# The order of the seven products in the first step of a fast matrix product

## The chip, the cores and the metric

The kernel runs on one core of one Trainium2 chip. The metric is the device time of one launch in microseconds (us). The engines are TensorE (PE in the rows; PEld is its weight load), VectorE (DVE), ScalarE (ACT), GpSimd (POOL) and SyncE (SP), which issues the transfers. Each runs its own program in order and waits for the others by semaphores.

## The reference

Two layers of a streaming encoder run for a prompt of 512 frames and 8 x 16 frames of running streams, 640 tokens together, width 1024. Three attention branches are mixed and added; what matters here is the end of each layer:

```
x = x + (ga * ya + gb * yb + gc * yc) @ p['w_o']
h2 = _rms(x, p['norm_ffn'])
gt, up = jnp.split(h2 @ p['w_ffn_in'], 2, axis=-1)      # D_FF = 2816
x = x + (jax.nn.silu(gt) * up) @ p['w_ffn_out']
```

## The kernel before

Every matrix product is done in three float32r passes: each operand is split into a high part (`..._hi`) and the rest (`..._lo`), and the passes hi x hi, hi x lo and lo x hi are added in PSUM. ScalarE makes the high parts (a copy, L1494), VectorE the rest (a subtraction: L2487 for the operands told of here).

The feed-forward input, 22 column pairs (a gate column and an up column of 128 features each), is taken one pair a step, in three groups of 8, 8 and 6 (`FF_GROUPS`); each group is followed by its rows of the output matrix (L902). The first two steps of a layer are plain: 8 blocks of the inner dimension, three passes, for both columns (`FF_PLAIN`; L1413 and L960). The other 20 (`FAST`) do the 2 x 2 x 2 block product with seven products instead of eight. `s` counts them; the change concerns `s == 0` alone, once in each of the two layers. I call it the first fast step.

**TensorE in a fast step** (L1448 to L1466). For each `i` of 0 to 6 it does `product(c, i, bank, i < 4)`: four blocks of the inner dimension, three matmuls of 128 x 128 by 320 columns each (L1433, L1434, L1435), so 12 matmuls a product. The bank is the step's first bank plus (0, 1, 2, 3, 0, 2, 3)[i]. Products 0 to 3 start banks 0 to 3 of the step; product 4 is added onto what product 0 left in bank 0, products 5 and 6 onto banks 2 and 3. In front of a product it waits

- for `lo_made`, VectorE's count of operand remainders in the order 0 to 6;
- in the first fast step before products 1, 2, 3 and 5 for `th_split`, the split sums of the activations;
- before product 4 for `first_out`: ScalarE has copied product 0 out of bank 0 into `sg`;
- before product 5 for the second, before product 6 for the third addition of VectorE (`part_made`), which have read banks 2 and 3.

The right-hand operands in the rows are `h_hi`, `h_lo` for products 0, 4 and 6 and `th_hi`, `th_lo` for 1, 2, 3 and 5.

**ScalarE**, after the plain steps: `operand_hi` 5 and 6 of the first fast step, `plain_hi(1)` (`act_hi<-ff_act`, which waits for VectorE's product `plain_act(1)` of the second plain step), then the fast steps (L1889 to L1909). In each: the copy `sg<-ps` that gives `first_out` (it waits for product 0), the high parts of operands 0 to 3 of the next step, each as soon as this step's product with that number has read the buffer, then for i = 4 the SiLU of half the gate column (L1902, `silu_half`), then operands 4, 5 and 6, and last the SiLU of the other half (L1908).

**VectorE** (L2547 to L2581): operand remainder 0 of the next step; addition 1 (`part<-sg,ps`, bank 1), remainder 1; addition 2, remainder 2; addition 3, remainder 3; remainder 4; addition 4 (after product 5), the multiplication with the SiLU (L2101); remainder 5; addition 5 (after product 6), remainder 6; the second multiplication and the split of the result (L2497, L2499).

**GpSimd** makes the sums of weight blocks for the operands two fast steps on (L1997 to L2004); from the second step on the first three wait for operand remainder 3 of the step before, and the fourth for remainder 6.

**SyncE** loads the weight chunks (L833), a chunk as soon as the remainders and sums that read its buffer are made.

All waits for the end of a product go over one counter, `w_used`, to which TensorE adds one a product; `BASE[c]` is its value at the start of the step of chunk c.

Of the kernel before, what the change touches and what calls it, by code (L numbers as in the profile page):

```python
# [67 lines left out]
PRODUCTS = 7  # L68
STEPS, ROWS, MADE, BASE = [], [], {_c: _c + 1 for _c in range(C_FF)}, {}
# [17 lines left out]
FAST = [_c for _steps in STEPS for _c in _steps][FF_PLAIN:]  # L87
SUMS = 4
OPERANDS = ((0, 0, 0), (2, 0, 0), (3, 0, 0), (1, 0, 0), (0, 0, 512), (0, 1, 512), (4, 0, 0))


AHEAD = (0, 1, C_FF, C_FF + 1)
# [190 lines left out]
def build_program(nc, io):  # L283
    ctx = ExitStack()
    with ctx:
# [574 lines left out]
        def _(pe):  # L860
# [23 lines left out]
            for L in range(DEPTH):  # L884
# [487 lines left out]
                for n in range(KD):  # L1372
                    c = C_OUTS + n
# [65 lines left out]
                for q, nk in enumerate(FF_GROUPS):  # L1439
                    added = 2 * TT * (q + 1)  # L1440
                    own_wait(pe, pe_tick)
                    for j, c in enumerate(STEPS[q]):
                        jg = j0 + j
                        if jg == 0:
                            continue
                        if c not in FAST:
                            for u, used in ((0, silu_ready), (1, act_ready)):
                                pe.wait_ge(lo_made.sem, lo_made.at(L, MADE[c + u]))  # L1448
                                pe.wait_ge(used.sem, used.at(L, jg - 1))
                                pe.wait_ge(h_copied.sem, h_copied.at(L, 2 * (TT - T_COPIED)))  # L1450
                                column_tile((q + 3 + 2 * (j % 2) + u) % 4, c + u, 0, KD, h_pair).then_inc(w_used.sem, 1)
                            continue
                        s = FAST.index(c)
                        pe.wait_ge(silu_ready.sem, silu_ready.at(L, jg - 1))
                        pe.wait_ge(act_ready.sem, act_ready.at(L, jg - 1))
                        for i in range(PRODUCTS):
                            bank = (bank_base(q, j) + (0, 1, 2, 3, 0, 2, 3)[i]) % 8
                            if q and j < 2 and i < 4:
                                pe.wait_ge(x_added.sem, x_added.at(L, added - 7 + 4 * j + i))
                            if s == 0 and i in (1, 2, 3, 5):  # L1460
                                pe.wait_ge(th_split.sem, th_split.at(L, {1: 1, 2: 2, 3: 3, 5: 4}[i]))
                            if i == 4:
                                pe.wait_ge(first_out.sem, first_out.at(L, s + 1))
                            if i > 4:
                                pe.wait_ge(part_made.sem, part_made.at(L, 5 * s + i - 3))
                            product(c, i, bank, i < 4)  # L1466
                    j0 += nk

                    def act_bank_free(n):
                        if n == 0:  # L1470
                            pe.wait_ge(act_ready.sem, act_ready.at(L, j0 - 1))
                        if n == 4:
                            pe.wait_ge(silu_ready.sem, silu_ready.at(L, j0))
                            pe.wait_ge(part_made.sem, part_made.at(L, 5 * (FAST.index(STEPS[q][-1]) + 1)))
                        if n >= 8:
                            pe.wait_ge(x_added.sem, x_added.at(L, added + n - 7))

                    for og in range(2):
                        for k in range(nk // 2):
                            if og == 0 and k == nk // 2 - 1:  # L1480
                                pe.wait_ge(act_ready.sem, act_ready.at(L, j0))
                                own_wait(pe, pe_tick)
                            if q == len(FF_GROUPS) - 1 and og and k == nk // 2 - 2:
                                last_two(ROWS[q][-2], 512, act_pair, 2 * k, first_bank(q) + TT,
                                         lambda: norm_transposes(0, 0, L + 1) if L + 1 < DEPTH else None)
                                break
                            row_chunk(ROWS[q][nk // 2 * og + k], 512, act_pair, 2 * k, k == 0, k == nk // 2 - 1,
                                      first_bank(q) + TT * og, lambda t: act_bank_free(TT * og + t))
# [3 lines left out]
        def _(act):  # L1492
# [6 lines left out]
            for L in range(DEPTH):  # L1499
# [390 lines left out]
                for q, nk in enumerate(FF_GROUPS):  # L1890
                    for j, c in enumerate(STEPS[q]):
# [2 lines left out]
                        s, jg, bank = FAST.index(c), sum(FF_GROUPS[:q]) + j, bank_base(q, j)  # L1894
                        for i in range(PRODUCTS):
                            if i == 0:
                                act.wait_ge(w_used.sem, w_used.at(L, BASE[c] + 1))
                                act.wait_ge(act_ready.sem, act_ready.at(L, jg - 1))
                                copy(sg[:, jg % 2, HALF:NTOK], ps[:, bank % 8, 0:HALF]).then_inc(first_out.sem, 1)
                            if i == 4:  # L1900
                                act.wait_ge(w_used.sem, w_used.at(L, BASE[c] + 5))
                                act.activation(sg[:, jg % 2, 0:HALF], ps[:, bank % 8, 0:HALF], ACT.Silu).then_inc(silu_half.sem, 1)  # L1902
                            if j + 1 < nk:
                                operand_hi(c + 2, i, BASE[c] + i + 1)
                            elif i == 4:
                                row_hi(ROWS[q][0], BASE[c] + 5)
                        act.wait_ge(part_made.sem, part_made.at(L, 5 * s + 5))
# [101 lines left out]
        def _(dve):  # L2009
# [9 lines left out]
            for L in range(DEPTH):  # L2019
# [528 lines left out]
                for q, nk in enumerate(FF_GROUPS):  # L2548
                    for j, c in enumerate(STEPS[q]):
# [3 lines left out]
                        at = lambda n: ps[:, (bank + n) % 8, 0:HALF]  # L2553

                        def summed(dst, a, n, used):
                            dve.wait_ge(w_used.sem, w_used.at(L, BASE[c] + used))
                            return dve.tensor_tensor(dst, a, at(n), ALU.add).then_inc(part_made.sem, 1)

                        for i in range(PRODUCTS):
                            if i == 1:  # L2560
                                dve.wait_ge(first_out.sem, first_out.at(L, s + 1))
                                summed(part[:, 0, :], sg[:, jg % 2, second], 1, 2)
                                dve.drain()
                            if i == 2:
                                summed(part[:, 1, :], part[:, 0, :], 2, 3)
                                dve.drain()
                            if i == 3:
                                summed(part[:, 1, :], part[:, 1, :], 3, 4)
                            if i == 5:
                                summed(part[:, 2, :], part[:, 0, :], 2, 6)  # L2570
                                dve.wait_ge(silu_half.sem, silu_half.at(L, s + 1))
                                dve.drain()
                                mul(ff_act[:, first], sg[:, jg % 2, first], part[:, 2, :])
                            if i == 6:
                                summed(part[:, 0, :], part[:, 0, :], 3, PRODUCTS)
                            if j + 1 < nk:
                                operand_lo(c + 2, i)
                            elif i == 4:
# [153 lines left out]
```

## Time and profile before

| what | value |
|---|---|
| device time, median of three runs | 2118.14 us |
| lowest and highest of the three | 2117.05, 2118.57 us |
| span of the profiled execution | 2115.1 us |
| TensorE busy in it | 2088.8 us, 99% of the span |
| VectorE, ScalarE, GpSimd busy | 66%, 46%, 19% |
| transfers | 207.84 MB, mean 98 GB/s |

The span goes from the first to the last instruction of the profiled execution; the device time of a run also holds what lies around it, 3.0 us by the median. The profiled execution's device time is not listed apart from the runs. A matmul's end is modelled in the trace: one of 320 columns is shown 0.31 us long, while the next starts 0.147 us after it, so "idle" in front of a TensorE row is about 0.16 us shorter than the delay of its start. Starts are what the argument goes by.

### The profile page before, as it was taken

The page shows a single profiled execution, that of the slowest core. Times are in us where ns is not written, and L with a number is a line of the kernel's source. Part 1 is how long each engine was busy: PE and PEld are TensorE (multiplying, and loading weights), DVE is VectorE, ACT ScalarE, POOL GpSimd, SP SyncE. Part 2 cuts the span into 40 slices and gives each one's busy share as a digit, 9 for nine tenths or more (in the row PEclk, how much of TensorE's full clock was granted, in tenths as well). Part 3 has the DMA queues.
Part 4 walks back from the last instruction along what each step waited for, and adds up shares of the span by engine and source line. Part 5 has one row for each costly group of instructions (what it writes and reads, how often), then busy time and mean ns, then how long its engine had stood idle before and what let it go on. Part 6 is the DMA issues. An engine that isn't in the chain of part 4 may idle for free.

```text
span 2115.1 us, 36960 instructions
## 1 busy us (share of the span) xinstructions
PE 2088.8 (99%) x13616; PEld 1878.8 (89%) x13616; DVE 1393.8 (66%) x2839; ACT 964.3 (46%) x2054; POOL 395.3 (19%) x287
## 2 busy tenths in 40 slices
PE   9999999999999999999999999999999999999999
PEld 8998878888979989989899987788899899899897
DVE  4467876646749838739445778766476696496493
ACT  4336676566335314324232467665663353243241
POOL 1120030300014214224011200203000152241230
PEclk9999999999999999999999999999999999999999
DMA  6234234132322222222232332241413212122222
GB/s 221 76 111 126 71 102 137 61 136 91 131 79 88 83 80 90 81 80 80 79 139 77 111 116 89 81 139 63 172 64 133 93 68 90 70 90 81 80 90 80
DMA packets 90682, 207.84 MB, mean 98 GB/s; under 512 B 20676, under 2 KB 46920, under 8 KB 90184
## 3 DMA queue, kind: packets, MB, share of 16 engines
q1 hardware_dynamic: 90504, 205.48, 28.8%
q8 instruction: 110, 1.80, 0.3%
q14 instruction: 68, 0.56, 0.1%
HBM read 181.50 MB, written 23.95 MB: 97 GB/s over the span
## 4 chain that ended last, share of the span: by engine, by line
PE 90%; DVE 4%; ACT 3%; issue 1%; DVEq 1%; POOL 1%; DMA 0%; SPq 0%; ACTq 0%
PE ps L902 28%; PE ps L948 15%; PE ps L1433 8%; PE ps L1435 8%; PE ps L1434 8%; PE ps L960 7%; PE ps L1124 2%; PE ps L1144 2%; PE ps L1020 2%; PE ps L1065 1%; PE ps L1238 1%; PE ps L1039 1%; PE ps L1413 1%; PE ps L1203 1%; POOL rsq L1974 1%
## 5 line engine op out<-in xcount | busy, mean ns | idle before, releaser
L1494 ACT ACTIVATE w_hi<-raw 128x1024 fp32r<-128x1024 f32 (+4 forms) x172 | 171.2, 998 | 399.5 <-PE ps L902 369.3
L2029 DVE TENSOR_TENSOR w_lo<-raw,w_hi 128x1024 fp32r<-128x1024 f32 (+4 forms) x124 | 139.1, 1123 | 180.1 <-ACT w_hi L1494 176.1
L948 PE MATMUL ps<-h_hi,w_hi 128*128 128x320 f32 x768 | 246.1, 320 | 0.0
L948 PE MATMUL ps<-h_hi,w_lo 128*128 128x320 f32 x768 | 237.2, 309 | 0.0
L948 PE MATMUL ps<-h_lo,w_hi 128*128 128x320 f32 x768 | 237.2, 309 | 0.0
L1433 PE MATMUL ps<-th_hi,op_hi 128*128 128x320 f32 x640 | 197.8, 309 | 4.0 <-issue 4.0
L1974 POOL TENSOR_TENSOR rsq<-ssq,mhalf 128x12 f32<-128x12 f32 (+3 forms) x56 | 117.1, 2092 | 443.1 <-DVE ssq L2107 383.2
L1435 PE MATMUL ps<-th_hi,op_lo 128*128 128x320 f32 x640 | 197.9, 309 | 0.0
L1434 PE MATMUL ps<-th_lo,op_hi 128*128 128x320 f32 x640 | 197.7, 309 | 0.0
L902 PE MATMUL ps<-w_hi,act_hi 128*128 128x512 f32 x440 | 174.5, 396 | 0.0
L902 PE MATMUL ps<-w_lo,act_hi 128*128 128x512 f32 x440 | 174.4, 396 | 0.0
L902 PE MATMUL ps<-w_hi,act_lo 128*128 128x512 f32 x440 | 174.4, 396 | 0.0
L1494 ACT ACTIVATE op_hi<-w_sums 128x512 fp32r<-128x512 f32 x160 | 100.2, 631 | 143.4 <-PE ps L1435 118.3
L2492 DVE TENSOR_TENSOR w_lo<-raw,w_hi 128x1024 fp32r<-128x1024 f32 x48 | 59.8, 1249 | 158.0 <-ACT w_hi L1494 158.0
L948 PEld LDWEIGHTS ps<-h_hi,w_hi 128*128 128x128 f32 x768 | 144.4, 188 | 5.1 <-issue 4.1
L1434 PE MATMUL ps<-h_lo,op_hi 128*128 128x320 f32 x480 | 148.4, 309 | 0.0
L1433 PE MATMUL ps<-h_hi,op_hi 128*128 128x320 f32 x480 | 148.3, 309 | 0.0
L1435 PE MATMUL ps<-h_hi,op_lo 128*128 128x320 f32 x480 | 148.2, 309 | 0.0
L902 PE MATMUL ps<-w_hi,h_hi 128*128 128x384 f32 (+3 forms) x440 | 146.4, 333 | 0.3 <-DVE w_lo L2029 0.3
L902 PE MATMUL ps<-w_lo,h_hi 128*128 128x384 f32 (+3 forms) x440 | 146.2, 332 | 0.0
L902 PE MATMUL ps<-w_hi,h_lo 128*128 128x384 f32 (+3 forms) x440 | 145.9, 332 | 0.0
L1997 POOL TENSOR_TENSOR w_sums<-raw 128x512 f32<-128x512 f32 x40 | 63.9, 1598 | 438.4 <-DMA raw<-in_weights 215.5
(376 smaller groups left out, 5401.7 us busy)
## 6 DMA issues: line engine op xcount, KB each, us to landing
raw<-in_weights SPq DMA_DIRECT2D x212, 512.0 KB, 3.3
gates<-gst SPq DMA_DIRECT2D x72, 160.0 KB, 1.8
g<-gates SPq DMA_DIRECT2D x12, 960.0 KB, 6.3
raw<-in_weights SPq DMA_DIRECT2D x24, 384.0 KB, 2.9
ktb<-in_cache_fox_kt SPq DMA_DIRECT2D x16, 384.0 KB, 4.2
vc<-in_cache_fox_v SPq DMA_DIRECT2D x16, 384.0 KB, 3.7
x_sb<-in_x_prompt SPq DMA_DIRECT2D x8, 512.0 KB, 5.1
out_y_prompt<-x_sb SPq DMA_DIRECT2D x8, 512.0 KB, 3.4
```

The source lines that it names most:

```text
L902: mm = pe.matmul(ps[:, bank % 8, 0:width], x_pair[x][:, k0 + kk, t * P:(t + 1) * P], w[:, kk * width:(kk + 1) * width], start=first and kk ...
L948: mm = pe.matmul(ps[:, 5, 0:HALF], w[:, kk * P:(kk + 1) * P], h_pair[x][:, kk, half * HALF:(half + 1) * HALF], start=kk == 0 and n == 0, s ...
L960: mm = pe.matmul(ps[:, 2 * pair + half, 0:HALF], w[:, (w0 + kk) * P:(w0 + kk + 1) * P], x_pair[x][:, kk, half * HALF:(half + 1) * HALF], s ...
L1020: last = pe.transpose(ps[0:cols, bank, n * P:n * P + rows], src, cst("ident", 0, rows, rows))
L1433: pe.matmul(ps[:, bank, 0:HALF], op_hi[i][:, a], x_hi, start=first and kk == 0, stop=False, skip_group_check=not first)
L1434: pe.matmul(ps[:, bank, 0:HALF], op_hi[i][:, a], x_lo, start=False, stop=False, skip_group_check=not first)
L1435: mm = pe.matmul(ps[:, bank, 0:HALF], op_lo[i][:, a], x_hi, start=False, stop=kk == 3, skip_group_check=not first)
L1494: return act.activation(dst, src, ACT.Copy, scale=scale)
L1974: pool.tensor_tensor(rsq[:, n % RSLOT, 0:width], ssq[:, n % RSLOT, 0:width], mhalf[:, 0:width], ALU.pow).then_inc(sq_root.sem, 1)
L1997: pool.tensor_tensor(w_sums[:, 0, :], up_first(c), up_second(c), ALU.add).then_inc(sums_made.sem, 1)
L2029: dve.tensor_tensor(low[:, 0:width], raw[raw_slot(c)][:, 0:width], high[:, 0:width].bitcast(F32), ALU.subtract).then_inc(lo_made.sem, 1)
L2492: dve.tensor_tensor(w_lo[c % 2][:, :], raw[raw_slot(c)][:, :], w_hi[c % 2][:, :].bitcast(F32), ALU.subtract).then_inc(lo_made.sem, 1)
```

## The change

In the first fast step of each layer TensorE takes the products in the order 0, 4, 1, 2, 3, 5, 6. Banks, operands and the `first` flag stay with a product's number. `taken(c, i)` tells the others at which value of `w_used` product i is done, so that in the first fast step they wait for: 1 (product 0), 3, 4, 5 (products 1, 2, 3), 2 (product 4), 6 and 7 (products 5, 6). ScalarE's, VectorE's, GpSimd's and SyncE's instructions stay in the order in which they were.

```diff
--- before.py
+++ after.py
@@ -87,6 +87,13 @@
 FAST = [_c for _steps in STEPS for _c in _steps][FF_PLAIN:]
 SUMS = 4
 OPERANDS = ((0, 0, 0), (2, 0, 0), (3, 0, 0), (1, 0, 0), (0, 0, 512), (0, 1, 512), (4, 0, 0))
+
+
+FIRST_ORDER = (0, 4, 1, 2, 3, 5, 6)
+
+
+def taken(c, i):
+    return BASE[c] + (FIRST_ORDER.index(i) if c == FAST[0] else i) + 1
 
 
 AHEAD = (0, 1, C_FF, C_FF + 1)
@@ -1453,7 +1460,7 @@
                         s = FAST.index(c)
                         pe.wait_ge(silu_ready.sem, silu_ready.at(L, jg - 1))
                         pe.wait_ge(act_ready.sem, act_ready.at(L, jg - 1))
-                        for i in range(PRODUCTS):
+                        for i in FIRST_ORDER if s == 0 else range(PRODUCTS):
                             bank = (bank_base(q, j) + (0, 1, 2, 3, 0, 2, 3)[i]) % 8
                             if q and j < 2 and i < 4:
                                 pe.wait_ge(x_added.sem, x_added.at(L, added - 7 + 4 * j + i))
@@ -1894,14 +1901,14 @@
                         s, jg, bank = FAST.index(c), sum(FF_GROUPS[:q]) + j, bank_base(q, j)
                         for i in range(PRODUCTS):
                             if i == 0:
-                                act.wait_ge(w_used.sem, w_used.at(L, BASE[c] + 1))
+                                act.wait_ge(w_used.sem, w_used.at(L, taken(c, 0)))
                                 act.wait_ge(act_ready.sem, act_ready.at(L, jg - 1))
                                 copy(sg[:, jg % 2, HALF:NTOK], ps[:, bank % 8, 0:HALF]).then_inc(first_out.sem, 1)
                             if i == 4:
-                                act.wait_ge(w_used.sem, w_used.at(L, BASE[c] + 5))
+                                act.wait_ge(w_used.sem, w_used.at(L, taken(c, 4)))
                                 act.activation(sg[:, jg % 2, 0:HALF], ps[:, bank % 8, 0:HALF], ACT.Silu).then_inc(silu_half.sem, 1)
                             if j + 1 < nk:
-                                operand_hi(c + 2, i, BASE[c] + i + 1)
+                                operand_hi(c + 2, i, taken(c, i))
                             elif i == 4:
                                 row_hi(ROWS[q][0], BASE[c] + 5)
                         act.wait_ge(part_made.sem, part_made.at(L, 5 * s + 5))
@@ -2553,26 +2560,26 @@
                         at = lambda n: ps[:, (bank + n) % 8, 0:HALF]
 
                         def summed(dst, a, n, used):
-                            dve.wait_ge(w_used.sem, w_used.at(L, BASE[c] + used))
+                            dve.wait_ge(w_used.sem, w_used.at(L, taken(c, used)))
                             return dve.tensor_tensor(dst, a, at(n), ALU.add).then_inc(part_made.sem, 1)
 
                         for i in range(PRODUCTS):
                             if i == 1:
                                 dve.wait_ge(first_out.sem, first_out.at(L, s + 1))
-                                summed(part[:, 0, :], sg[:, jg % 2, second], 1, 2)
+                                summed(part[:, 0, :], sg[:, jg % 2, second], 1, 1)
                                 dve.drain()
                             if i == 2:
-                                summed(part[:, 1, :], part[:, 0, :], 2, 3)
+                                summed(part[:, 1, :], part[:, 0, :], 2, 2)
                                 dve.drain()
                             if i == 3:
-                                summed(part[:, 1, :], part[:, 1, :], 3, 4)
+                                summed(part[:, 1, :], part[:, 1, :], 3, 3)
                             if i == 5:
-                                summed(part[:, 2, :], part[:, 0, :], 2, 6)
+                                summed(part[:, 2, :], part[:, 0, :], 2, 5)
                                 dve.wait_ge(silu_half.sem, silu_half.at(L, s + 1))
                                 dve.drain()
                                 mul(ff_act[:, first], sg[:, jg % 2, first], part[:, 2, :])
                             if i == 6:
-                                summed(part[:, 0, :], part[:, 0, :], 3, PRODUCTS)
+                                summed(part[:, 0, :], part[:, 0, :], 3, 6)
                             if j + 1 < nk:
                                 operand_lo(c + 2, i)
                             elif i == 4:
```

TensorE's program where product 0 ends in the first layer. `h_hi_49,op_hi0_98` is product 0; `op_hi1` and `op_hi4` are the operands of products 1 and 4; the semaphores that an instruction waits for stand in brackets. Before:

```order
L1433 MATMUL ps<-h_hi_49,op_hi0_98 128x320
L1434 MATMUL ps<-h_lo_50,op_hi0_98 128x320
L1435 MATMUL ps<-h_hi_49,op_lo0_101 128x320
L1433 MATMUL ps<-th_hi_94,op_hi1_99 128x320 [waits lo_made,th_split]
L1434 MATMUL ps<-th_lo_95,op_hi1_99 128x320
L1435 MATMUL ps<-th_hi_94,op_lo1_102 128x320
```

And in the changed kernel, whose lines of `product` are numbered seven higher:

```order
L1440 MATMUL ps<-h_hi_49,op_hi0_98 128x320
L1441 MATMUL ps<-h_lo_50,op_hi0_98 128x320
L1442 MATMUL ps<-h_hi_49,op_lo0_101 128x320
L1440 MATMUL ps<-h_hi_49,op_hi4_106 128x320 [waits lo_made,first_out]
L1441 MATMUL ps<-h_lo_50,op_hi4_106 128x320
L1442 MATMUL ps<-h_hi_49,op_lo4_107 128x320
```

Product 4, with its wait for `first_out`, now stands right behind product 0.

The same program in front of product 5, the fifth and the sixth product of the step. Before:

```order
L1433 MATMUL ps<-h_hi_49,op_hi4_106 128x320
L1434 MATMUL ps<-h_lo_50,op_hi4_106 128x320
L1435 MATMUL ps<-h_hi_49,op_lo4_107 128x320
L1433 MATMUL ps<-th_hi_94,op_hi5_108 128x320 [waits lo_made,part_made,th_split]
L1434 MATMUL ps<-th_lo_95,op_hi5_108 128x320
L1435 MATMUL ps<-th_hi_94,op_lo5_109 128x320
```

And in the changed kernel:

```order
L1440 MATMUL ps<-th_hi_94,op_hi3_104 128x320
L1441 MATMUL ps<-th_lo_95,op_hi3_104 128x320
L1442 MATMUL ps<-th_hi_94,op_lo3_105 128x320
L1440 MATMUL ps<-th_hi_94,op_hi5_108 128x320 [waits lo_made,part_made,th_split]
L1441 MATMUL ps<-th_lo_95,op_hi5_108 128x320
L1442 MATMUL ps<-th_hi_94,op_lo5_109 128x320
```

Product 3, not 4, now ends in front of product 5, which keeps its place and its waits.

## Rows read from the trace of the kernel before

**Rows 1.** The page: span and the chain that ended last, by engine

```profile
span 2115.1 us, 36960 instructions
...
PE 90%; DVE 4%; ACT 3%; issue 1%; DVEq 1%; POOL 1%; DMA 0%; SPq 0%; ACTq 0%
```

**Rows 2.** TensorE's waits, whole span: line, releaser, us in total, times, longest

```profile
PE ps L1433 <- issue: 4.0, 2, 2.2
PE ps L865 <- DMA norm_row<-in_norms: 2.6, 1, 2.6
```

**Rows 3.** Timeline, first layer, TensorE: start, us, engine, line, operation, [idle before, releaser]

```profile
661.39 0.31 PE L1433 MATMUL ps<-th_hi,op_hi 128*128 128x320 f32 x1
...
666.68 0.31 PE L1433 MATMUL ps<-h_hi,op_hi 128*128 128x320 f32 x1
...
670.36 0.38 PE L1433 MATMUL ps<-th_hi,op_hi 128*128 128x320 f32 x1 [1.76 <-issue]
...
672.20 0.31 PE L1433 MATMUL ps<-h_hi,op_hi 128*128 128x320 f32 x1
```

**Rows 4.** Timeline, first layer, first fast step, ScalarE

```profile
662.73 0.74 ACT L1494 ACTIVATE act_hi<-ff_act 128x640 fp32r<-128x640 f32 x1 [1.69 <-DVE ff_act L2101]
663.38 0.42 ACT L1494 ACTIVATE sg<-ps 128x320 f32<-128x320 f32 x1
...
666.32 1.25 ACT L1494 ACTIVATE op_hi<-w_sums 128x512 fp32r<-128x512 f32 x2 [1.07 <-POOL w_sums L2001]
668.63 0.44 ACT L1902 ACTIVATE sg<-ps 128x320 f32<-128x320 f32 x1 [1.06 <-PE ps L1435]
```

**Rows 5.** Timeline, first layer, first fast step, VectorE

```profile
659.64 0.68 DVE L2487 TENSOR_TENSOR op_lo<-raw,op_hi 128x512 fp32r<-128x512 f32 x1
...
669.78 0.48 DVE L2557 TENSOR_TENSOR part<-part,ps 128x320 f32<-128x320 f32 x1
...
670.96 0.48 DVE L2557 TENSOR_TENSOR part<-part,ps 128x320 f32<-128x320 f32 x1
671.36 0.68 DVE L2487 TENSOR_TENSOR op_lo<-w_sums,op_hi 128x512 fp32r<-128x512 f32 x1
671.96 0.68 DVE L2487 TENSOR_TENSOR op_lo<-raw,op_hi 128x512 fp32r<-128x512 f32 x1
...
674.08 1.78 DVE L2487 TENSOR_TENSOR op_lo<-raw,op_hi 128x512 fp32r<-128x512 f32 x1
```

**Rows 6.** Timeline, second layer, TensorE

```profile
1709.32 0.31 PE L1433 MATMUL ps<-th_hi,op_hi 128*128 128x320 f32 x1
...
1718.75 0.38 PE L1433 MATMUL ps<-th_hi,op_hi 128*128 128x320 f32 x1 [2.23 <-issue]
...
1720.59 0.31 PE L1433 MATMUL ps<-h_hi,op_hi 128*128 128x320 f32 x1
```

**Rows 7.** Timeline, second layer, ScalarE

```profile
1711.79 0.42 ACT L1494 ACTIVATE sg<-ps 128x320 f32<-128x320 f32 x1
```

**Rows 8.** Timeline, second layer, VectorE

```profile
1718.17 0.48 DVE L2557 TENSOR_TENSOR part<-part,ps 128x320 f32<-128x320 f32 x1
...
1719.35 0.48 DVE L2557 TENSOR_TENSOR part<-part,ps 128x320 f32<-128x320 f32 x1
```

**Rows 9.** Timeline, first layer, second fast step: product 5 on TensorE

```profile
682.76 0.31 PE L1433 MATMUL ps<-th_hi,op_hi 128*128 128x320 f32 x1
```

**Rows 10.** Timeline, first layer, VectorE: addition 2 of the second and the fifth fast step

```profile
682.08 0.48 DVE L2557 TENSOR_TENSOR part<-part,ps 128x320 f32<-128x320 f32 x1
...
718.96 0.48 DVE L2557 TENSOR_TENSOR part<-part,ps 128x320 f32<-128x320 f32 x1
```

**Rows 11.** Timeline, first layer, GpSimd: first weight sum two steps on

```profile
672.21 1.59 POOL L1997 TENSOR_TENSOR w_sums<-raw 128x512 f32<-128x512 f32 x1 [4.08 <-DVE op_lo L2487]
```

**Rows 12.** Stretches: bounds, us, busy (x) PE, PEld, DVE, ACT, POOL, PEclk, DMA, GB/s

```profile
1716.00:1719.00 3.00, 0.77 (x6) 0.54 (x5) 2.82 (x5) 0.96 (x2) 0.53 (x1) 1.00 0.00 0
1719.00:1723.00 4.00, 4.00 (x29) 4.00 (x29) 3.91 (x7) 1.03 (x2) 2.24 (x2) 1.00 0.22 60
```

## The prediction

> **What bounds the kernel now.** I read the page first. TensorE makes up 90% of the chain that ended last over a span of 2115.1 us [rows 1], so any delay of TensorE's program that isn't made up for elsewhere counts one to one. Then the list of TensorE's waits, to see what there is to win. Its largest entry is the place of the change: 4.0 us in two waits at L1433, one a layer [rows 2]. "issue" means that the profile names no releaser; the timeline has to show it. TensorE's timeline of the first layer has one hole, in front of product 5 of the first fast step, whose first matmul starts at 670.36 [rows 3]. VectorE's second addition, which frees that bank, starts at 669.78 and takes 0.48, so it ends at 670.26 [rows 5], 0.10 before the restart. In the second layer the addition ends at 1718.17 + 0.48 = 1718.65 [rows 8], and product 5 starts 0.10 later, at 1718.75 [rows 6]. So the hole is a wait for addition 2, and a handoff between engines costs 0.10 here.
>
> **The pace of TensorE.** Products 1, 2 and 3 take 666.68 - 661.39 = 5.29, so 1.763 a product [rows 3]. The first product after a hole takes 672.20 - 670.36 = 1.84, 0.08 more. How much is lost now: product 5 could have started at 666.68 + 1.76 = 668.44 and starts at 670.36, 1.92 late, and 2.00 with the slow restart. In the second layer product 1 starts at 1709.32, so four products later product 5 could have started at 1709.32 + 7.05 = 1716.37; it starts at 1718.75 [rows 6], 2.38 late, 2.46 with the restart. 4.46 in all is the most that the order can win.
>
> **What the change removes.** Between product 0 and product 5 there are still four products. Product 5 waits for addition 2, and VectorE comes to addition 2 at 669.78 after a row of work that doesn't hang on TensorE. With the new order addition 2 also needs product 2, now one place later. If TensorE ran without a hole it would be done early enough; with the hole found below it is done at about 669.4, still before 669.78. So addition 2 stays where it is. Reordering alone thus can't shorten the step: product 5 can't start before 670.36 in either order.
>
> **What it adds.** Product 4 is put onto bank 0, and bank 0 is free only when ScalarE has copied product 0 out. That copy starts at 663.38 and takes 0.42 [rows 4]. Is it early enough? Product 0 ends (the next product starts) at 661.39 [rows 3]. The copy doesn't stand ready at that time: it is queued behind `act_hi<-ff_act` at 662.73, which had waited 1.69 for VectorE's multiplication of the second plain step [rows 4]. Nothing of that comes earlier by the change. Before, products 1 to 3 covered this; now product 4 waits. Its other wait, operand 4, is met: that remainder is made at 659.64 + 0.68 = 660.32 [rows 5].
>
> First layer: the copy ends at 663.80, product 4 starts at 663.90 instead of 661.39. The new hole is 2.51, and 2.59 with the restart.
> Then 1.84 for product 4 and 5.29 for products 1 to 3: product 5 could start at 671.03. Its bank is free at 670.26 and the sums are made, so it starts at 671.03 with no hole. Product 6 starts at 672.79, against 672.20 before [rows 3]: +0.59.
> Second layer: the copy ends at 1711.79 + 0.42 = 1712.21 [rows 7]; product 4 starts at 1712.31 instead of 1709.32, a hole of 2.99. Product 5 starts at 1719.44 (free since 1718.65), product 6 at 1721.20 against 1720.59 [rows 6]: +0.61.
> Together +1.20: the old hole (4.46) goes, a longer one (5.66) comes.
>
> **What lies behind TensorE.** ScalarE makes operand 3 of the next step when product 3 is done. Before, it did so together with operand 2 in the pair that starts at 666.32 [rows 4]. Now product 3's last matmul starts at 671.03 - 0.15 = 670.88 and, shown 0.31 long [rows 3], is done at 671.19. VectorE's addition 3 moves from 670.96 to about 671.22, ScalarE's operand 3 starts there too and takes 0.63 (half of 1.25), so remainder 3 starts at about 671.88 instead of 671.36, +0.52 [rows 5]. ScalarE then does the SiLU (0.44) and operand 4 (0.63), each starting 0.09 before the shown end of the one in front, as 662.73 + 0.74 against 663.38 [rows 4]: 671.76, 672.11, done at 672.74. Remainder 4 starts at about 672.76 instead of 671.96, +0.8 [rows 5]. Before, the SiLU stood at 668.63 and hid all that [rows 4]. VectorE thus leaves the step up to 0.8 late while TensorE leaves it 0.59 late. In the second fast step addition 2 ends at 682.56 [rows 10] and product 5 starts at 682.76 [rows 9]: a slack of 0.20, of which the handoff takes 0.10. With VectorE +0.8 product 5 could start at 683.46, by TensorE's own pace at 683.35. So 0 to 0.11 a layer is added there. Afterwards it does not grow: three rounds of VectorE take 718.96 - 682.08 = 36.88, 12.29 each [rows 10], seven products take 12.34, so VectorE gains 0.05 a step.
>
> At one point the lag could be smaller. GpSimd's first weight sum starts at 672.21, released by remainder 3 [rows 11], so it comes 0.52 later, not 0.8. The subtraction at 674.08 takes 1.78, one beside an idle GpSimd 0.68 [rows 5]. By these rows VectorE is slow while GpSimd runs, and with 0.3 less of common time it might win 0.1 to 0.2 back. The Trainium skill (GPSIMD Engine Reference, "8. Key points") states that GpSimd shares its SBUF interfaces with VectorE and gets in the way of instructions with two SBUF inputs; by that rule VectorE leaves the step nearer +0.6 and the second step adds nothing, so +1.20 instead of +1.42.
>
> The sum: +1.20 at least and +1.42 at most by these rows; I take +1.3, between them, since the 0.8 follows from the queue and what is won beside GpSimd is not measured. These two waits are TensorE's largest entry, and the next is one for a transfer at the start of the program [rows 2], so nothing I can see gives the delay back. The span goes from 2115.1 to 2116.4, and the median of the runs, 3.0 above the span, from 2118.14 to 2119.4.
>
> **The rivals.**
> A, the order pays: the new wait isn't there, because ScalarE's copy comes earlier, and addition 2 too. For it speaks that the largest wait of the kernel stands here. Against it: the copy starts at 663.38 behind a wait for VectorE, and VectorE's addition 2 doesn't hang on TensorE. It would give up to -4.46: 2113.7. This is the one case that is faster by more than 0.2%, and only just.
> B, the delay is given back, for instance by an engine that now reaches a shared point in better order: within the +1.3, so 2118.1. For it: with 90% of the chain on TensorE the other tenth is elsewhere [rows 1], and a wait there could shrink. Against: a wait shrinks only where what is waited for doesn't itself hang on TensorE, and the one such wait shown is at the start, ahead of the change [rows 2].
> C, slower by more than 0.2%: the hole costs clock. TensorE ran at the full granted clock (1.00) through the hole of 2.38 and after it [rows 12]. The new holes are 2.51 and 2.99, longer than either. If the clock fell to its lower level, 1.2 GHz, a product, 1.763 at the full clock, would take 1.763 longer. It decides from 2.9 us of extra, so from one product at the lower clock in both layers. With two products in both layers it is 7.1 + 1.3 = +8.4: 2126.5. Against it: the trace shows no drop behind the hole that is there.
> The Trainium skill (TensorE: Matmul & The Clock Gate, "Part 1: The HAM clock gate") has TensorE fall to half its clock after a long enough idle time and come back only after steady work. By that rule C is possible in kind; the trace agrees so far as the full clock goes.
> D, VectorE's lag doesn't stay at 0.8 but is paid again each step, for its round with GpSimd gets longer: 0.3 more a round over five steps and two layers would be +3 in all, 2122.4. Against it: GpSimd starts when VectorE's remainder 3 is done, so from the second step on the two run in the old phase.
>
> **How the numbers follow.** What a measurement of this kernel can tell from no change is about 0.2%, 4.2 us; the three runs lie within 1.5 us. My forecast (+1.3) gets 0.78, B 0.12, A 0.02, C 0.04, D 0.04. A is faster by over 0.2% only when it is nearly whole: faster 0.01. Slower by over 0.2% is C and little else: 0.04. The rest, 0.95, is within 0.2%. The range: from 2117.3 (B less 0.8 of spread) to 2121.8 (the forecast with 1 us of spread between runs, and most of D). C and A are left out. The forecast's own range is 2118.4 to 2120.4.
>
> **What would show it.** In the trace after, TensorE's first matmul of product 4 (h_hi with op_hi at L1440) follows product 0 after a start delay of 2.5 in the first layer and 3.0 in the second (shown as idle of 2.3 to 2.4 and 2.8), product 5 follows product 3 with none, and TensorE's waits at that line add up to some 5.2 instead of 4.0. The copy `sg<-ps` stays at its time, 0.10 before the restart. Product 6 starts 0.6 later than before, the remainders 3 and 4 of VectorE 0.5 and 0.8 later. PEclk stays at 1.00. I am wrong if the copy comes earlier than about 661.3, if the clock falls behind the new hole, if the hole in front of product 5 remains, or if VectorE holds TensorE up in the steps after the second.

## The result, and the profile after

| | kernel before | changed kernel |
|---|---|---|
| device time, median of 20 runs | 2117.99 us | 2120.47 us |
| lowest and highest | 2116.88, 2119.06 | 2119.78, 2122.60 |
| ratio of the changed to before | | 1.0014, 95% interval 1.0008 to 1.0021 |
| span of the profiled execution | 2115.1 | 2120.7 |
| mean granted TensorE clock in it | 1.000 | 0.998 |

The changed kernel is 2.5 us slower. That is 0.12% and within the 0.2% of my "no change", but clear of noise, and nearly twice the 1.3 us that I had forecast. The profiled execution is among the slowest of the 20 (2122.46 us), so a second one of the same kernel is read beside it (`after_again`, 2120.12 us, the common kind). Line numbers of the changed kernel are seven higher than before.

TensorE's list of waits, whole span of the first profile of the changed kernel (what waited, for whom: us in total, times, longest), which answers [rows 2]:

```profile
PE ps L1440 <- ACT sg L1501: 5.2, 2, 2.8
PE ps L872 <- DMA norm_row<-in_norms: 2.8, 1, 2.8
```

The two waits are still the largest entry, now 5.2 us instead of 4.0, and they have a named releaser: ScalarE's copy of product 0. TensorE's timeline of the first fast step of the first layer in that profile, against [rows 3]:

```profile
664.69 0.41 PE L1440 MATMUL ps<-h_hi,op_hi 128*128 128x320 f32 x1 [2.45 <-ACT sg L1501]
...
665.78 0.47 PE L1440 MATMUL ps<-h_hi,op_hi 128*128 128x320 f32 x1
666.58 0.47 PE L1440 MATMUL ps<-h_hi,op_hi 128*128 128x320 f32 x1
```

The hole stands in front of product 4, as foretold. But behind it something new is seen: the L1440 rows, every third matmul of a product, go from 0.44 us apart to 0.80 apart, so 0.267 from one matmul's start to the next instead of 0.147, and are shown 0.47 long instead of 0.31. The stretches of the same profile (bounds, us, busy (x count) of PE, PEld, DVE, ACT, POOL, then the granted clock, DMA share, GB/s), against [rows 12]:

```profile
665.50:669.00 3.50, 3.50 (x16) 3.50 (x15) 3.50 (x3) 0.00 (x0) 3.35 (x2) 0.51 0.37 138
669.00:672.00 3.00, 3.00 (x22) 3.00 (x22) 1.80 (x4) 0.76 (x2) 0.00 (x0) 1.00 0.00 0
...
1716.90:1720.30 3.40, 3.40 (x15) 3.40 (x14) 3.33 (x2) 0.00 (x0) 2.78 (x2) 0.51 0.25 99
```

The granted clock is at half, the lower of the two levels (1.2 GHz), for some 13 matmuls behind the hole, in both layers. (The count in brackets is of the matmuls that run in a stretch, so it holds those that lie across its bounds.) Each of them takes 0.12 us more, so a fall costs TensorE 13 x 0.12, about 1.5 us. The second profile shows one fall, in the second layer only:

```profile
1714.40:1717.80 3.40, 3.40 (x15) 3.40 (x14) 3.40 (x2) 0.00 (x0) 2.94 (x2) 0.51 0.30 119
```

Its first layer is undisturbed, and there the predicted steps can be measured. TensorE and ScalarE:

```profile
663.96 0.42 PE L1440 MATMUL ps<-h_hi,op_hi 128*128 128x320 f32 x1 [2.44 <-ACT sg L1501]
...
672.86 0.31 PE L1440 MATMUL ps<-h_hi,op_hi 128*128 128x320 f32 x1
...
683.53 0.41 PE L1440 MATMUL ps<-th_hi,op_hi 128*128 128x320 f32 x1
684.08 0.31 PE L1440 MATMUL ps<-th_hi,op_hi 128*128 128x320 f32 x1
```

```profile
662.84 0.74 ACT L1501 ACTIVATE act_hi<-ff_act 128x640 fp32r<-128x640 f32 x1 [1.83 <-DVE ff_act L2108]
663.48 0.42 ACT L1501 ACTIVATE sg<-ps 128x320 f32<-128x320 f32 x1
```

The copy stands behind `act_hi` as before [rows 4] and ends at 663.90; product 4 starts 0.06 later. Product 6 (672.86) starts 8.90 after product 4, which is 1.84 + 5.29 + 1.76 = 8.89 as worked out, so there is no hole in front of product 5.

### The profile page after: what moved, and what is told of

The parts are those of the page before. It is cut to its first block, busy times and chain, and to the rows that moved or that the text cites. A ratio compares the mean times of both kernels' runs of the same rounds, so it can differ in the third digit from the quotient of the medians.

```text
span 2120.7 us, 36960 instructions
## 1 busy us (share of the span) xinstructions
PE 2092.5 (99%) x13616; PEld 1881.6 (89%) x13616; DVE 1394.6 (66%) x2839; ACT 963.5 (45%) x2054; POOL 394.5 (19%) x287
## 4 chain that ended last, share of the span: by engine, by line
PE 87%; DVE 6%; ACT 3%; issue 1%; DVEq 1%; POOL 1%; DMA 0%; SPq 0%; ACTq 0%
PE ps L909 28%; PE ps L955 14%; PE ps L1440 8%; PE ps L1442 8%; PE ps L1441 8%; PE ps L967 5%; PE ps L1131 2%; PE ps L1151 2%; PE ps L1027 2%; PE ps L1072 1%; PE ps L1245 1%; DVEq L2029 1%; PE ps L1046 1%; PE ps L1210 1%; POOL rsq L1981 1%
## 5 line engine op out<-in xcount | busy, mean ns | idle before, releaser
L1440 PE MATMUL ps<-th_hi,op_hi 128*128 128x320 f32 x640 | 198.8, 311 | 0.0
L1440 PE MATMUL ps<-h_hi,op_hi 128*128 128x320 f32 x480 | 148.9, 310 | 5.2 <-ACT sg L1501 5.2
```

Of the source, the lines that this page charges most:

```text
L1440: pe.matmul(ps[:, bank, 0:HALF], op_hi[i][:, a], x_hi, start=first and kk == 0, stop=False, skip_group_check=not first)
```

## The experiments

All times are medians of device time. I call **clean** those executions of the kernel before whose mean granted clock was 1.000. The runs list a clock for every execution, which the three times ahead of the prediction do not show: of 79 executions of the kernel before that ran beside the experiments, 28 had 1.000 and took 2116.82 to 2117.80 us (median 2117.20), 51 had 0.999 and took 2117.75 to 2119.89 (median 2118.5). Of the 20 executions of the changed kernel none had 1.000. That gave two theories. C: part of the loss is clock, lost behind the hole, and the kernel before loses some too. W: the loss is all in waits, and the clock is by the way.

**Filling the new hole (after_filled).** Against the changed kernel:

```diff
                             product(c, i, bank, i < 4)
+                            if s == 0 and i == 0:
+                                filler(c, 4, (bank + 1) % 8)
+                def filler(c, i, bank):
+                    pe.wait_ge(lo_made.sem, lo_made.at(L, BASE[c] + i + 1))
+                    for n in range(12):
+                        kk = n % 4
+                        pe.matmul(ps[:, bank, 0:HALF], op_hi[i][:, kk * P:kk * P + P], OPERAND_H[i](kk)[0], start=n == 0, stop=n == 11)
```

> The changed order, and TensorE does 12 matmuls of 320 columns more (into a bank that product 1 then starts anew, about 1.76 us) between product 0 and the wait for ScalarE's copy, so that the hole of 2.5 and 3.0 us is mostly filled with work and nothing starts later. Theory C (clock): the changed order costs 1.2 us by its waits and the rest by matmuls at 1.2 GHz behind the hole; with the hole filled the clock stays at 1.000 in both layers, and the time falls from 2120.5 to about 2118.2 to 2119.2, with a narrower spread. Theory W (waits alone, the rest of the loss sits in VectorE's and ScalarE's order behind the hole): the filling changes nothing, 2120.5.

Measured: 2118.51 us (2118.24 to 2119.17), 11 of 11 executions at 1.000. With 24 matmuls more a launch, the kernel is 2.0 us faster. TensorE's timeline in the first layer:

```profile
660.97 1.92 PE L1450 MATMUL ps<-h_hi,op_hi 128*128 128x320 f32 x12
663.57 0.41 PE L1440 MATMUL ps<-h_hi,op_hi 128*128 128x320 f32 x1 [0.69 <-ACT sg L1510]
```

The twelve added matmuls fill the hole down to 0.69; nothing slow follows. W falls. It also gives the price of the waits alone: 2118.51 - 2117.20 = +1.3 us against the clean kernel before. The profiles give somewhat more. From the end of product 0 (660.97 here, 661.39 before) to product 6 of the second fast step (685.02, 684.52) it is 0.92 more in the first layer, and 0.80 more in the second (1709.87 to 1734.26 against 1709.32 to 1732.91): +1.7 together. No run shows why the medians have 0.4 less.

**Filling the old hole (before_filled).** The kernel before, with the same `filler` on operand 5, in front of product 5, behind waits for the buffers that it uses:

```diff
                             product(c, i, bank, i < 4)
+                            if s == 0 and i == 4:
+                                pe.wait_ge(silu_ready.sem, silu_ready.at(L, 2))
+                                pe.wait_ge(act_ready.sem, act_ready.at(L, 2))
+                                pe.wait_ge(th_split.sem, th_split.at(L, 4))
+                                filler(c, 5, bank_base(0, 3) % 8)
```

> The old order, and 12 matmuls more in the hole in front of product 5 (into a bank of the next step). Theory C: the kernel before, too, loses clock in some executions behind its hole of 1.9 and 2.4 us, which is why its 20 times lie in two heaps, near 2117.0 and near 2118.4; filled, only the lower heap is left, about 2117.0, clock 1.000. Theory W: the two heaps have another cause and stay, median 2118.0.

Measured: 2117.31 us (2116.57 to 2118.12), 11 of 11 at 1.000. The heap at 0.999 is gone: the hole of the kernel before costs clock too.

**Where the kernel before falls (before_again).** The kernel before, unchanged.

> The kernel before once more, unchanged, for a second profile of it. 20 of 33 executions had a mean granted clock of 0.999 and took 2118.05 to 2119.27, 13 had 1.000 and took 2116.97 to 2117.36. If the profile falls in the first kind, theory C expects about ten to fifteen matmuls at 0.47 us instead of 0.31 behind the hole of 2.4 us in the second layer and none behind the shorter one in the first; if in the second kind, no such matmul.

Measured: 2118.37 us, clock 0.999. TensorE's timeline and the stretches of the first layer, against [rows 3] and [rows 12]:

```profile
670.09 0.38 PE L1433 MATMUL ps<-th_hi,op_hi 128*128 128x320 f32 x1 [1.92 <-issue]
...
672.84 0.47 PE L1433 MATMUL ps<-h_hi,op_hi 128*128 128x320 f32 x1
```

```profile
670.80:674.20 3.40, 3.40 (x15) 3.40 (x14) 2.60 (x6) 0.63 (x1) 2.10 (x2) 0.50 0.20 54
```

The number of slow matmuls (about 13) was as expected, the place was not: the clock fell behind the shorter hole (shown as 1.92) and not behind that of the second layer (shown as 2.25). So the longer of two holes in one execution isn't always the one that costs.

**The copy first (after_copy_first).** The changed kernel, with ScalarE's copy of product 0 moved ahead of `plain_hi(1)`:

```diff
                 for i in (5, 6):
                     operand_hi(FAST[0], i, MADE[C_FF + 3])
+                act.wait_ge(w_used.sem, w_used.at(L, BASE[FAST[0]] + 1))
+                act.wait_ge(act_ready.sem, act_ready.at(L, 1))
+                copy(sg[:, 0, HALF:NTOK], ps[:, bank_base(0, 2) % 8, 0:HALF]).then_inc(first_out.sem, 1)
                 plain_hi(1)
...
-                            if i == 0:
+                            if i == 0 and s:
```

> The changed order, and ScalarE copies product 0 out ahead of act_hi of the second plain step instead of behind it. By my account of the hole product 4 then starts 0.7 us after product 0 instead of 2.5 and 3.0, and product 5 waits for VectorE's addition 2 as in the kernel before (0.10 after its end), with a hole of some 1.1 to 1.5. TensorE loses 2.0 and 2.4 us in two holes each, so the time is that of before: theory C 2117.0 (no hole long enough for the clock), theory W 2118.0. If the copy isn't what product 4 waits for, it stays at 2120.5.

Measured: 2116.86 us (2116.59 to 2117.49), 11 of 11 at 1.000. TensorE, first layer:

```profile
662.03 0.41 PE L1440 MATMUL ps<-h_hi,op_hi 128*128 128x320 f32 x1 [0.53 <-ACT sg L1501]
...
670.30 0.39 PE L1440 MATMUL ps<-th_hi,op_hi 128*128 128x320 f32 x1 [0.97 <-issue]
```

One hole has become two short ones, 0.53 and 0.97 (0.53 and 1.45 in the second layer), and product 5 starts where it started in the kernel before. Product 6 of the second fast step, too, starts as long after the start of the first as in the clean profile of before (24.89 in both in the first layer, 25.36 and 25.35 in the second). The clean time of before is reached, in every execution. So the queue in front of the copy was the reason for the new hole, and product 5 cannot start before addition 2 in either order.

**A third of the filling (after_third_filled).** As after_filled, with `range(4)` instead of `range(12)`.

> The changed order with 4 matmuls more (0.59 us) instead of 12 between product 0 and the wait for the copy: holes of 1.9 and 2.4 us, as long as those of the kernel before, though at another place. Theory C (the length of the hole decides how often the clock falls): the clock falls about as often as in the kernel before, 0.999 in half of the executions, 1.000 in the rest, never in both layers; times 2118.4 to 2120.5 in two heaps, median about 2119.3. If it is the place and not the length that counts: all at 0.998 to 0.999 as in the changed kernel, 2120.5.

Measured: 2121.03 us, spans 2116.9 to 2120.1 with a median of 2118.1. Three executions spent about 1 us more than the others outside the span, so the spans are the better measure: 0.6 us under the changed kernel's, whose median span is 2118.7. Two of 11 executions kept clock 1.000, three had 0.998. Holes of 1.9 and 2.4 us behind the first product lost clock in 9 of 11 executions, holes of the same length behind the fifth in 51 of 79; with 11 executions these shares can't be told apart. What I had called "never in both layers" missed: the clock of 0.998, which in the first profile of the changed kernel went with a fall in both layers, came three times in 11 here and never in the 79.

**The old hole, longer (before_longer_hole).** The kernel before; VectorE makes addition 1 twice in the first fast step:

```diff
+                                if s == 0:
+                                    dve.wait_ge(w_used.sem, w_used.at(L, BASE[c] + 2))
+                                    dve.tensor_tensor(part[:, 0, :], sg[:, jg % 2, second], at(1), ALU.add)
+                                    dve.drain()
                                 summed(part[:, 0, :], sg[:, jg % 2, second], 1, 2)
```

> The old order; in the first fast step VectorE makes addition 1 twice (the same sum, 0.57 us more ahead of addition 2), so that the holes in front of product 5 become 2.5 and 3.0 us, as long as the changed kernel's, at their old place. Theory C: the waits cost 1.1 to 1.2 us and the clock falls in every execution, as in the changed kernel: 2120.0 to 2120.6, spans of 2118 and more, no execution at 1.000. If the new place of the hole (behind the first product instead of the fifth) is what costs the clock, it falls in some 6 of 10 executions as in the kernel before, and the median is 2119.3.

Measured: 2119.44 us (2119.25 to 2120.55), none of 11 at 1.000, nine at 0.999, two at 0.998. TensorE in the first and in the second layer:

```profile
671.23 0.39 PE L1433 MATMUL ps<-th_hi,op_hi 128*128 128x320 f32 x1 [2.35 <-issue]
...
1721.65 0.39 PE L1433 MATMUL ps<-th_hi,op_hi 128*128 128x320 f32 x1 [2.48 <-issue]
```

The slow matmuls stand behind the first hole alone. Half a hit: with 0.6 us more in the first layer no execution keeps its clock, as C said. But the hole of the second layer grew by only 0.25, to 2.6 and not to 3.0, so the waits cost about 0.9 and not 1.1 to 1.2. With that and one fall (1.5) the time comes to 2117.20 + 0.9 + 1.5 = 2119.6; my 2120.0 to 2120.6 wanted longer waits, and two falls in one execution are rare here (2 of 11).

**act_lo late, old order (before_rest_late).** VectorE's `plain_rest(1)`, 1.9 us beside GpSimd, moved behind addition 2:

```diff
                     operand_lo(FAST[0], i)
-                plain_rest(1)
...
                                 operand_lo(c + 2, i)
                             elif i == 4:
                                 ff_lo(ROWS[q][0])
+                            if s == 0 and i == 3:
+                                plain_rest(1)
```

> The old order, and VectorE does act_lo of the second plain step (1.9 us beside GpSimd) behind operand remainder 3 of the first fast step instead of ahead of remainder 0. If addition 2 ends 1.9 us earlier, product 5 waits 0.0 to 0.1 in the first layer and 0.5 in the second: 3.8 to 4.3 us less than before, 2113.7 to 2114.2. If the hole in front of product 5 was something else than addition 2, no change: 2118.0.

Measured: 2116.48 us (2115.78 to 2117.04), 11 of 11 at 1.000; ratio 0.9994, 0.9985 to 1.0004. Of the 4 us that I expected, 1.7 came against the 2118.2 of before in the same session, and 1.0 of these is clock (2118.2 against the clean 2117.20). TensorE, first layer:

```profile
668.79 0.39 PE L1433 MATMUL ps<-th_hi,op_hi 128*128 128x320 f32 x1 [0.45 <-issue]
...
682.19 0.41 PE L1433 MATMUL ps<-th_hi,op_hi 128*128 128x320 f32 x1 [0.83 <-DVE part L2556]
```

The hole of 1.76 became 0.45, but the second fast step now has one of 0.83, in front of its product 5. VectorE has nearly the same work up to its second addition 2 whatever its order: that addition ends 20.99 after product 0 here (661.14 to 682.13) and 21.17 in the kernel before (661.39 to 682.56), where it was only 0.10 ahead of need [rows 9, 10]. The old hole had let VectorE catch up.

**act_lo on GpSimd, old order (before_rest_gpsimd).** As the last, but the subtraction is GpSimd's, behind its weight sums, and VectorE waits for it before the multiplication.

```diff
-                plain_rest(1)
...
+                    if s == 1:
+                        pool.wait_ge(plain_high.sem, plain_high.at(L, 2))
+                        pool.tensor_tensor(act_lo[:, 1, :], ff_act[:, :], act_hi[:, 1, :].bitcast(F32), ALU.subtract).then_inc(act_ready.sem, 1)
...
+                                if s == 0:
+                                    dve.wait_ge(act_ready.sem, act_ready.at(L, 2))
                                 mul(ff_act[:, first], sg[:, jg % 2, first], part[:, 2, :])
```

> The old order, with act_lo of the second plain step made by GpSimd behind its weight sums (it idles from 668.1 to 672.2) instead of by VectorE. With act_lo only moved within VectorE's program 2116.5 was reached, and TensorE then waited for addition 2 of the second fast step (0.83 and 0.85 us): VectorE's total work bounds that stretch. Taking 0.7 to 1.9 us of it off: 1 to 2 us better than that, 2114.8 to 2115.8. If GpSimd's subtraction slows VectorE by as much as it takes off, 2116.5; if VectorE waits for it before the multiplication, up to 2118.

Measured: 2116.91 us (2116.26 to 2117.14), no better than the late `act_lo`. Five of the 11 executions have a clock of 0.999, yet they are not slower than the others (2116.26 to 2116.97 against 2116.74 to 2117.14), and the profiled one is at 1.000. So 0.999 alone doesn't prove a fall that costs time; in the kernel before it came with 1.3 us more. GpSimd and VectorE, first layer:

```profile
668.28 1.81 POOL L2008 TENSOR_TENSOR act_lo<-ff_act,act_hi 128x640 fp32r<-128x640 f32 x1 [0.16 <-issue]
```

```profile
667.45 1.23 DVE L2490 TENSOR_TENSOR op_lo<-w_sums,op_hi 128x512 fp32r<-128x512 f32 x1
...
669.16 1.48 DVE L2490 TENSOR_TENSOR op_lo<-w_sums,op_hi 128x512 fp32r<-128x512 f32 x1
```

The remainder at 669.16 takes 1.48 beside GpSimd's subtraction, where one beside an idle GpSimd takes 0.68 [rows 5]. VectorE is spared `act_lo` (1.91) and pays 1.3 of it back in its own subtractions: 0.8 in this one, and 0.5 in the one at 667.45, which now runs beside GpSimd's last weight sum; TensorE still waits 0.62 in the first step and 0.26 in the second.

**act_lo late, new order (after_rest_late).** The same move in the changed kernel.

> The changed order, with VectorE's act_lo of the second plain step behind operand remainder 3 of the first fast step. The copy, and so the hole in front of product 4, does not hang on it: holes of 2.5 and 3.0 stay, and so does the fall of the clock: 2120.0 to 2120.5, no gain of the 1.7 us that the same edit gave in the old order. If addition 2 were still part of the path in the new order, it gains 1 to 2 us: 2118.5 to 2119.5.

Measured: 2123.37 us (2121.95 to 2124.91), 9 runs, clocks 0.997 to 0.999. I had expected no harm; it is 2.9 us slower than the changed kernel. VectorE, then TensorE, first layer:

```profile
669.50 0.49 DVE L2563 TENSOR_TENSOR part<-sg,ps 128x320 f32<-128x320 f32 x1 [2.31 <-PE ps L1442]
```

```profile
686.10 0.41 PE L1440 MATMUL ps<-th_hi,op_hi 128*128 128x320 f32 x1 [0.85 <-DVE part L2563]
```

VectorE stands idle 2.31 for the late product 1, with `act_lo` still to do, and in the second step TensorE waits 0.85 for it, in both layers. That is 1.7 of the 2.9. Most of the rest is clock: in this profile 21 matmuls start in the 5.6 us from 1716.2 on, where 38 would at the full clock.

**Both edits, new order (after_both).** The diffs of after_copy_first and of the late `act_lo` together.

> The changed order with both edits: the copy of product 0 ahead of act_hi, and act_lo behind operand remainder 3. In the changed order the late act_lo alone cost 3 us (2123.4), which I put down to VectorE waiting 2.3 us for the late product 1 and then having act_lo still to do (TensorE waits 0.85 for addition 2 of the second step), and to the clock. With the early copy product 1 ends at about 665.7, before VectorE comes to addition 1, so neither is left but the 0.85: about 2116.5, clock 1.000, as the late act_lo gives in the old order. If the late act_lo harms by itself in this order: 2118 or more. If the new order pays once ScalarE is quick: below 2116.

Measured: 2116.50 us (2115.85 to 2116.80), 11 of 11 at 1.000; ratio 0.9993, 0.9984 to 1.0002. The harm of the late `act_lo` is gone with the hole, and the waits left at TensorE in the second step are 0.86 and 0.83. The same time as the late `act_lo` in the old order (2116.48): with VectorE as the bound of this stretch, the order of TensorE's products made no difference.

**The changed kernel again (after_again).** Unchanged; its rows stand above.

> The changed kernel once more, unchanged, for a second profile. The first profile had slow matmuls behind both holes (span 2120.7); most executions have spans near 2118.4. Theory C expects one stretch of some 12 to 16 slow matmuls, behind one of the two holes alone, and none behind the other.

Measured: 2120.12 us, clock 0.999, one stretch of some 13 slow matmuls, as expected, behind the hole of the second layer.

## Why the prediction was right or wrong

The sum of what the runs showed: the waits cost +1.3 (after_filled against the clean kernel before). The clock costs the changed kernel 2120.47 - 2118.51 = 2.0 on the median, and it cost the kernel before 2117.99 - 2117.20 = 0.8 already. 1.3 + 2.0 - 0.8 = +2.5, the difference measured. The three add up by construction, since each is a difference of the same medians. The size of the clock's part has a check of its own in the rows: in the second layer product 6 starts 10.45 after product 4 with a fall (1713.15 to 1723.60, after_again) and 8.91 without (1712.82 to 1721.73, after_filled), so a fall costs 1.5 us.

- **Product 4 waits for ScalarE's copy: right.** The row names it. Product 4 started 2.60 late in the undisturbed first layer (at 663.96; product 0's last matmul starts at 661.21, so 661.36 was possible) against 2.51 worked out. Of the 0.09, the wait for VectorE's multiplication ahead of `act_hi`, which I had taken as unmoved, gives 0.14 more (1.83 against 1.69), and the handoff 0.04 less (0.06 against 0.10).
- **No hole in front of product 5, and addition 2 stays: right.** Addition 2 and product 6 follow as worked out (8.90 against 8.89).
- **VectorE leaves the step late and holds product 5 of the second step up by 0 to 0.11: right for the wait, but a term is missing.** Product 5 starts at 683.53 with the long first matmul (0.41) of a restart, where the pace from 676.38 on (product 1 of that step) gives 676.38 + 7.05 = 683.43: 0.10. But the restart is slow as well: the next row of its line follows after 0.55 instead of 0.44. I had counted this slow restart behind the holes of the first fast step and left it out here; it adds 0.11 a layer. With it, and with the 0.1 more of the first layer's hole, the rows give +0.9 and +0.8, +1.7 together, against my 1.20 to 1.42. The +1.3 of the medians hits my sum better than its terms deserve. GpSimd's smaller overlap gave VectorE nothing back: addition 2 of the second step starts at 683.00 against 682.08, 0.9 late, not 0.6, and remainder 5 still takes 1.78. So the lower sum (+1.20) that I had drawn from it did not come true.
- **The clock stays at 1.00: wrong, and that is the step that failed.** It was the mechanism of my rival C, which had 4 in 100; the clock is below 1.000 in 20 of 20 executions. I put its price at one or two products in both layers, at 1.763 more a product; what happens is some 13 matmuls, a little over one product, in one layer in the second profile and in both in the first. And a product at the lower level takes 12 x 0.267 = 3.2 us, 1.44 more and not 1.763: the level halves, the pace doesn't. So C came true at a size that stays within 0.2%. I argued from one profile that showed no drop behind its hole [rows 12]; 51 of 79 executions of the same kernel have one. The Trainium skill's rule (TensorE: Matmul & The Clock Gate, "Part 1: The HAM clock gate") that idle time costs TensorE half its clock is what these traces show: 0.51 behind the hole, 1.00 after.
- **A (the order pays): rightly small.** Even with the copy out of the way the order wins 0.3 at most by the medians (2116.86 against the clean 2117.20), and nothing by the rows up to the second step.
- **B (the delay is given back): no.** From the start of the first fast step of the first layer to that of the second it is 1047.93 in the kernel before (659.63 to 1707.56) and 1048.90 in after_filled (659.21 to 1708.11): the first layer's 0.9 is still there.
- **D (VectorE's lag is paid each step): no.** In the profiles of the changed kernel no wait of TensorE is listed in the steps after the second.
- **The time.** 2119.4 was forecast, 2120.47 measured. That is inside the range, but by luck: the range was held open for other reasons (D and the spread), and the forecast's own range ended at 2120.4. With the waits as the medians have them, the missing 1.1 is clock: 2.0 lost, 0.8 of it already contained in the median that I had added to. I had added a difference taken from a clean profile to a median of a mixture. My "3.0 above the span" shows the same: an execution's device time lies 1.8 above its own span in nearly all runs (2122.46 and 2120.7 for the first profile of the changed kernel), and the other 1.2 was clock and spread.

What stays open: what besides the length of a hole decides whether the clock falls. In one execution it fell behind the shorter of two holes. Equal holes brought a clock of 0.998 three times in 11 behind the first product of the step and never in 79 behind the fifth, so the place, or what follows it, may count too; holes at other places weren't tried. And 0.4 us of the waits, between the rows and the medians, has no explanation.

## What to carry to other kernels

Before a wait is moved to an earlier place in an engine's program, look at what the releasing engine has queued in front of the release; here a 0.42 us copy stood behind an operation that waited for a third engine. One profile is one execution: read the granted clock of all runs before trusting that a hole costs only its own length, for a hole of some 2 us in a busy TensorE cost 1.5 us more in clock here in most executions, and filling it with useless matmuls can make a kernel faster. And where two engines are nearly balanced over a stretch, a hole that is taken away returns a step later: 4.5 us of waiting were there, 0.7 could be had.

## What I had not expected of the hardware

- TensorE's clock fell to half behind holes of 1.9 to 3.0 us, for 12 or 13 matmuls of 320 columns mostly (0.267 us from start to start instead of 0.147), some 22 in the longest case seen. It mostly fell 0.7 to 1.4 us after the restart and not in the hole: in the first profile of the changed kernel the restart is at 664.69, the first slow matmul at 665.53. In the profile of after_rest_late it was low from the restart on.
- 24 throw-away matmuls in such holes made the changed kernel 2.0 us faster (2118.51 against 2120.47).
- A GpSimd subtraction taken over from VectorE (1.81 us) stretched VectorE's own from 0.68 to 1.48.
